# Hidden rows transposed two ticks later, and the gate's SiLU made by one ScalarE function

## The diff under test

The gate's activation writes SiLU in place of sigmoid, and DVE's gate product and its signal are gone; what waited for that signal waits for the activation. The transposes come at tick 7 after a pair's last one (6 for q = 0 and q = 10) in place of tick 5 (4 for q = 0), the high and low parts of the result one tick behind them, and the transposes go to the two banks of the up columns in place of those of the gate columns.

```diff
--- before.py
+++ after.py
@@ -125,6 +125,7 @@
         self.q = q
         self.sparing = SPARING if q else ()
         self.outs, self.sums = SETS if q in (0, 2, 5, 7, 9) else SETS[::-1]
+        self.turn = 6 if q in (0, 10) else 7
         self.tick = {}
 
 
@@ -789,9 +790,9 @@
 
             def hidden(g):
 
-                yield 4 + bool(g.q)
+                yield g.turn
                 for k in range(2):
-                    b = g.outs[k]
+                    b = g.outs[2 + k]
                     clear(b)
                     for m in range(2):
                         on.wait_ge(t_dve, (g.g, m))
@@ -1131,7 +1132,7 @@
                         if g.sparing:
                             free[k] = [(t_dve, (g.g, "sum", 2 * half + m))]
                         else:
-                            free[k] = [(t_dve, (g.g, m) if half else (g.g, "gate", m))]
+                            free[k] = [(t_dve, (g.g, m)) if half else (t_act, (g.g, m))]
                     if done:
                         t.then_inc(gemm.next(*done), 1)
 
@@ -1433,7 +1434,7 @@
                     start = g.tick["product", g.sparing[-1], 1] + 1
                     on.wait_ge(gemm, ("product", g.g, 1))
                     if g.q > 1:
-                        on.wait_ge(t_dve, (UPS[g.q - 1].g, "gate", 0))
+                        on.wait_ge(t_act, (UPS[g.q - 1].g, 0))
                     eng.copy(united[0], bank[g.sums[0]]).then_inc(t_act.next((g.g, "first")), 1)
                     yield g.last - start
                 on.wait_ge(n_dve, ("ffn", "root"))
@@ -1446,7 +1447,7 @@
                         on.wait_ge(t_dve, (g.g, "sum", m))
                     else:
                         on.wait_ge(gemm, ("half", g.g, m))
-                    eng.activation(hid(g.q)[:, m, :], united[m] if g.sparing else bank[g.outs[m]], ACT.Sigmoid,
+                    eng.activation(hid(g.q)[:, m, :], united[m] if g.sparing else bank[g.outs[m]], ACT.Silu,
                                    scale=roots_of("ffn")[:, m:m + 1]).then_inc(t_act.next((g.g, m)), 1)
 
             def shapes():
@@ -1460,13 +1461,13 @@
 
             def hidden(g):
 
-                yield 5 + bool(g.q)
+                yield g.turn + 1
                 for k in range(2):
                     c = BT * g.q + 2 * k
                     on.wait_ge(crossed, ("hidden", g.q, k))
                     if g.q > 3:
                         on.wait_ge(gemm, ("half", by["down1", (3, g.q // 4 - 1)].g, 1))
-                    eng.copy(HS[:, c % 16:c % 16 + 2, 0:T], bank[g.outs[k]].rearrange("p (c t) -> p c t", c=2)).then_inc(
+                    eng.copy(HS[:, c % 16:c % 16 + 2, 0:T], bank[g.outs[2 + k]].rearrange("p (c t) -> p c t", c=2)).then_inc(
                         upper.next(("hidden1", c), ("hidden1", c + 1)), 1)
 
             def convolved(g):
@@ -2139,23 +2140,16 @@
                     tt(united[m], united[m], bank[g.outs[m]], ALU.add).then_inc(t_dve.next((g.g, "sum", m)), 1)
                 for m in range(2):
                     yield g.last - start + 1 + m
-                    gate(g, m, united[m])
                     on.wait_ge(gemm, ("half", g.g, 2 + m))
                     on.wait_ge(t_dve, (g.g, "u5"))
                     tt(united[2 + m], united[2 + m], bank[g.outs[2 + m]], ALU.add).then_inc(t_dve.next((g.g, "sum", 2 + m)), 1)
                     on.wait_ge(t_dve, (g.g, "sum", 2 + m))
                     value(g, m, united[2 + m])
 
-            def gate(g, m, src):
+            def value(g, m, src):
 
                 on.wait_ge(t_act, (g.g, m))
                 part = hid(g.q)[:, m, :]
-                stt(part, src, roots_of("ffn")[:, m:m + 1], part, ALU.mult, ALU.mult).then_inc(t_dve.next((g.g, "gate", m)), 1)
-
-            def value(g, m, src):
-
-                on.wait_ge(t_dve, (g.g, "gate", m))
-                part = hid(g.q)[:, m, :]
                 stt(part, src, roots_of("ffn")[:, m:m + 1], part, ALU.mult, ALU.mult).then_inc(t_dve.next((g.g, m)), 1)
 
             def outs_of_pair(g):
@@ -2163,7 +2157,6 @@
                 for m in range(2):
                     if m:
                         yield 1
-                    gate(g, m, bank[g.outs[m]])
                     on.wait_ge(gemm, ("half", g.g, 2 + m))
                     value(g, m, bank[g.outs[2 + m]])
 
@@ -2191,11 +2184,11 @@
 
             def hidden(g):
 
-                yield 5 + bool(g.q)
+                yield g.turn + 1
                 for k in range(2):
                     c = BT * g.q + 2 * k
                     on.wait_ge(upper, ("hidden1", c))
-                    tt(HS[:, c % 16:c % 16 + 2, T:2 * T], bank[g.outs[k]].rearrange("p (c t) -> p c t", c=2),
+                    tt(HS[:, c % 16:c % 16 + 2, T:2 * T], bank[g.outs[2 + k]].rearrange("p (c t) -> p c t", c=2),
                        HS[:, c % 16:c % 16 + 2, 0:T].bitcast(F32), ALU.subtract).then_inc(
                         ready.next(("hidden1", c), ("hidden1", c + 1)), 1)
```

## The program it belongs to

```python
D_FF = 5632
h = rms_norm(x, g_ffn_pre[layer])
gate, up = jnp.split(h @ w_gate_up[layer], 2, axis=-1)
x = x + rms_norm((jax.nn.silu(gate) * up) @ w_down[layer], g_ffn_post[layer])
```

## Baseline

| what | value |
|---|---|
| median of 3 runs | 2629.32 us |
| the profiled execution's own time | 2628.6 us |
| its span | 2626.8 us |
| PE busy | 2599.3 us, 99% |
| DVE busy | 1927.0 us, 73% |
| ACT busy | 1519.5 us, 58% |
| chain that ended last | PE 93%, DVE 3%, DMA 1%, ACT 1%, issue 1% |
| granted TensorE clock | 0.999 |

### One profiled run, no edit

How to read it: one execution, slowest core, us unless ns; L and a number is a source line. 1 busy time by engine, 2 the same in 40 slices (tenths; PEclk the granted TensorE clock), 3 DMA queues, 4 the chain that set the end, 5 groups by cost and what they waited for, 6 DMA issues and landing times.

```text
span 2626.8 us, 36733 instructions
## 1 busy us (share of the span) xinstructions
PE 2599.3 (99%) x12854; PEld 2178.4 (83%) x12854; DVE 1927.0 (73%) x3513; ACT 1519.5 (58%) x2929; POOL 39.7 (2%) x56
## 2 busy tenths in 40 slices
PE   9999999999999999999999999999999999999998
PEld 7888888888887888788887888888888888888887
DVE  7877566565788578857877688776698768866875
ACT  7674555545655455545557665555666546655654
POOL 0000000000000000000003000000000000000000
PEclk9999999999999999999999999999999999999999
DMA  8444546555555665555565445545555555555554
GB/s 278 153 162 167 176 153 237 194 207 192 178 190 185 211 204 186 184 199 186 186 210 181 169 169 193 176 166 177 181 182 192 192 193 185 187 196 187 190 186 160
DMA packets 136810, 492.84 MB, mean 188 GB/s; under 512 B 15704, under 2 KB 16216, under 8 KB 135856
## 3 DMA queue, kind: packets, MB, share of 16 engines
q1 hardware_dynamic: 134064, 479.91, 54.0%
q0 software_dynamic: 2272, 10.31, 1.3%
q10 hardware_dynamic: 288, 0.26, 0.0%
HBM read 488.31 MB, written 4.21 MB: 187 GB/s over the span
## 4 chain that ended last, share of the span: by engine, by line
PE 93%; DVE 3%; DMA 1%; ACT 1%; issue 1%; SPq 0%; DVEq 0%; ACTq 0%
PE bank L702 92%; DMA raw<-in_ws_mix 1%; DVE u_t L1822 1%; DVE lo L1819 1%; DVE arena L1819 1%; PE bank L745 1%; PE bank L800 0%; ACT hi L1233 0%; ACT u_t L1449 0%; PE bank L836 0%; DVE arena L1822 0%; ACT sq_t L1338 0%; PE bank L993 0%; PE bank L964 0%; DVE arena L1826 0%
## 5 line engine op out<-in xcount | busy, mean ns | idle before, releaser
L1819 DVE TENSOR_TENSOR lo<-raw,hi 128x512 fp32r<-128x512 f32 x1784 | 1211.3, 691 | 590.4 <-ACT hi L1233 479.9
L1233 ACT CAST hi<-raw 128x512 fp32r<-128x512 f32 x1784 | 1088.3, 619 | 734.2 <-PE bank L702 710.2
L702 PE MATMUL bank<-hi,XS 128*128 128x512 f32 x2848 | 790.9, 393 | 2.1 <-ACT hi L1233 1.2
L702 PEld LDWEIGHTS bank<-hi,XS 128*128 128x128 f32 x2848 | 528.1, 188 | 114.0 <-ACT hi L1233 4.9
L702 PE MATMUL bank<-XS,hi 128*128 128x512 f32 x2224 | 613.4, 397 | 0.6 <-DVE XS L1822 0.6
L702 PE MATMUL bank<-hi,HS 128*128 128x512 f32 x1968 | 551.2, 391 | 0.0
L702 PE MATMUL bank<-lo,XS 128*128 128x512 f32 x1424 | 458.0, 390 | 0.0
L702 PEld LDWEIGHTS bank<-hi,HS 128*128 128x128 f32 x1968 | 366.7, 188 | 75.6 <-ACT hi L1233 1.3
L702 PEld LDWEIGHTS bank<-XS,hi 128*128 128x128 f32 x2224 | 380.7, 189 | 56.3 <-issue 4.0
L702 PEld LDWEIGHTS bank<-XS,lo 128*128 128x128 f32 x2224 | 341.1, 189 | 47.5
L702 PE MATMUL bank<-XS,lo 128*128 128x256 f32 x2224 | 354.2, 281 | 0.0
(11 more groups left out here) (222 smaller groups left out, 1283.7 us busy)
## 6 DMA issues: line engine op xcount, KB each, us to landing
raw<-in_ws_ffn SPq DMA_DIRECT2D x528, 512.0 KB, 3.4
raw<-in_ws_mix SPq DMA_DIRECT2D x338, 512.0 KB, 3.3
raw<-in_ws_ple SPq DMA_DIRECT2D x35, 512.0 KB, 3.3
arena<-in_gains POOLq DMA_DIRECT2D x4, 1024.0 KB, 7.1
X<-in_xt POOLq DMA_DIRECT2D x1, 2048.0 KB, 11.0
t5rows<-t5row POOLq DMA_DIRECT2D x8, 256.0 KB, 4.7
out<-arena SPq DMA_DIRECT2D x8, 256.0 KB, 3.1
X<-in_x SPq DMA_DIRECT2D x7, 256.0 KB, 5.6
```

The costliest lines, as they stand in the source:

```text
L702: return eng.matmul(o, l, r, start=start, stop=stop, skip_group_check=True)
L1233: eng.copy(hi[:, b % SPL, :], src).then_inc(halved.next(b), 1)
L1819: return eng.tensor_tensor(o, a, b, op)
```

## A guess before measuring

TensorE was taken to bound the kernel: 2629.3 us less 13.8 of waits at the pairs' ends is 2615.5; with restarts costing a little more than the waits, the forecast was 2615.2 us, range 2611.5 to 2620.

## Measured

New time over old: 0.9932, so faster.

The kernel after takes 2610.99 us (median of 4 runs, 2609.64 to 2612.03), beside 2628.98 us for the kernel before in the same comparison: 18.0 us less, ratio 0.9932 with a 95% interval of 0.9914 to 0.9949.

What follows compares the result with a forecast made beforehand.

Steps and rivals of the forecast that it cites:

- The bound: TensorE, busy 99% of the span, bounds the kernel; nearly all its idle time lies at the pairs' ends, 13.8 us.
- The restart: Restarting TensorE after each pair's stall costs a little more than the wait itself; forecast 2615.2 us beside 2615.5 without the wait.
- SiLU alone about covering the wait: In pair 10, dropping two gate products of some 0.75 us ends the last value product about 1.5 us earlier; wait 1.41.
- The later transposes: At pair ends, transposes come one or two ticks of 1.36 us later; the operand is there over a microsecond ahead.
- ScalarE: The gate's activation keeps its 0.72 us under the new function, off the path, with one table load of 1.28 us.
- The opposing case: Each pair loads two ScalarE tables, 28.2 us in all, holding TensorE up: 2643.7 us; slower by over 0.2%: chance 0.03.
- VectorE's low parts: VectorE's backlog of low parts behind the values, hidden by the stall, could become its own wait: a smaller shortfall, unsized.

## Looking back

### Why the prediction had the direction right and the size short

The main cause of the measured outcome is the stall of TensorE before the transposes. The first feed-forward's gate and up products are made in 11 groups, the pairs. At the end of each TensorE made two of eight transposes and then stood until VectorE's last value product was done, 1.41 us by the records in nine pairs, less in two, 13.8 us in all. The change removes all of it. A kernel with SiLU and 22 VectorE products less, but with the transposes moved so early that TensorE waits 13.8 us again, took 2627.12 us, ratio 0.9998 (0.9988 to 1.0007) to the kernel before: beyond the runs' spread neither the other function nor VectorE's relief is worth anything except through that wait.

- **The bound.** That TensorE sets the time, and that its waits at the pairs' ends lie on the path in full, was right: they are gone from the trace and the time fell by more than their sum. That nearly all of TensorE's idle time lay there was misread, though the sum doesn't use it: its span less its busy time was 27.5 us, of which the pairs hold 13.8, and some 12 lie in the first 30 and the last 37 us, which the change doesn't touch.
- **The restart, the step that failed.** The prediction, 2615.2 us, took off 13.8 us of recorded waits and allowed only 0.3 us in all for restarting TensorE after the eleven stalls, "a little more than the wait itself". The stretch from a pair's first transpose to the next weight matmul fell from 2.41 to 0.79 us in nine pairs, from 1.87 to 0.79 for q = 0 and from about 1.24 to 0.79 for q = 3: 9 x 1.62 + 1.08 + 0.45 = 16.1 us. The first activation of the next stage, behind all pairs, confirms it: it starts at 1414.2 us in place of 1430.3, also 16.1. So the restarts cost 2.3 us, 0.21 us each, about eight times what was allowed. Two things in the records account for it. A transpose is recorded as 272 ns, but eight unbroken ones take 1.03 us, so they start every (1.03 - 0.27) / 7 = 0.109 us and each overlaps the next by 0.163 us; idle time is counted from the recorded end of the last one before the stall, and that overlap is lost on top. And the longest transpose, the first behind a stall, took 329 ns with the stalls in place, and none took over 273 ns without, another 0.056. Together 0.22 us. TensorE's busy time shows it too: with the same matmuls it fell from 2599.3 to 2597.5 us.
- **The rest of the miss.** With the restarts at their measured size the sum would be 2629.3 less 16.1, 2613.2 us, within the stated range of 2611.5 to 2620; the measured time is another 2.2 us lower. Of these, 0.3 us is the kernel before, at 2628.98 in the comparison, and 0.5 is the difference of the spans of the two profiled executions, 16.6 us, over the 16.1. The medians differ by 18.0; the last 1.4 us are within the spread of the runs, which lie up to 2.4 us apart for either kernel, and nothing in the traces is shown to hold them, so their cause stays open. Thirteen further runs of the kernel before had a median of 2627.99 us, which is 17.0 above the kernel after. The mis-sized restarts and this rest together put the time 0.5 us below the lower end of the range; neither would have done it alone.
- **SiLU alone about covering the wait.** Nearly right, and too large in its size. With SiLU, two of VectorE's products of 0.75 us ahead of the last value product go, and it was to come 1.5 us earlier. From the start of a pair's first activation to the end of that product it is 5.33 us now in the last pair (1315.13 to 1320.46) and was 6.66 us (1329.59 to 1336.25), so 1.33 us earlier: VectorE starts its next instruction 0.66 us after the start of such a product, before its recorded 0.75 us are over, and two of them free 2 x 0.66. A stall that cost 1.62 us is then not quite covered: with SiLU alone, and the transposes where they were, 0.30 us of it was left in nine pairs and the kernel took 2614.34 us.
- **The later transposes.** Right in the main: a tick, TensorE's work on one weight block, is 1.36 us here, and two of them are more than the stall. The operand was to be there over a microsecond ahead; in the last pair, which moves by one tick, it was 0.96 us. With the later transposes alone, and the gate product kept, the kernel took 2612.61 us, with a stall of 0.26 us left only in the pair that moved by one tick. The two parts of the change are each nearly enough; together they leave no stall, and they don't add.
- **ScalarE.** Right: 722 against 723 ns for the activation, one table load of 1.283 us before and after. The opposing case, tables swapped in each pair, didn't come about, and among TensorE's listed waits none for VectorE's low parts appeared in the pairs.

The Trainium skill bears on the failed step: its page "TensorE: Matmul & The Clock Gate", section "Step-by-step: what each phase is for", says that the drain of one matmul overlaps the fill of the next, and that an isolated one can't hide its drain. The trace agrees, with 0.163 us of recorded overlap between transposes that follow each other and its loss at each stall.

### What to carry to other kernels

Where one engine bounds the kernel, look in its list of waits for the same line and releaser many times over, and move that consumer later among the work that is ready anyway: here the later transposes alone brought the kernel to 2612.61 us, while 22 saved products with the wait kept left it at 2627.12. What a removed stall gives back is read from start to start (the last work before it to the first ordinary work behind it) and not from the matmuls' recorded idle time, which leaves out the overlap that the engine loses. The weight loads in front of the stalled work gave a better estimate before the change: they had waited 16.4 us in the eleven stalls, beside 13.8 for the matmuls and 16.1 given back. To learn whether saved work or a removed wait made a gain, put the wait back with the work still saved.

### What the runs showed of the hardware

A stall of TensorE before its transposes cost 0.21 us beyond its recorded idle time here. With SiLU alone a hole of 0.30 us between transposes left no row in the list of TensorE's waits; it stands only in the weight loads (0.32 us) and in the group's length of 1.33 in place of 1.03 us. VectorE's product of 0.75 us (128x512, float32) held the next instruction back for only 0.66 us here, so a sum of recorded durations overstated what taking two of them away brings, 1.5 us for 1.33.
